# Triangular inverse of the RWKV chunks: 32x32 block transposes on VectorE in place of a second product on TensorE, and four level masks on GpSimd

### What is the reference?

```python
def step(state, inp):
    r_t, w_t, k_t, v_t, kk_t, ka_t = inp
    sa = jnp.einsum('dbhij,dbhj->dbhi', state, -kk_t)
    state = (state * w_t[..., None, :] + sa[..., :, None] * ka_t[..., None, :]
             + v_t[..., :, None] * k_t[..., None, :])
    y = jnp.einsum('dbhij,dbhj->dbhi', state, r_t)
    return state, y

state0 = jnp.zeros((2, B, H, N, N), f32)
_, ys = lax.scan(step, state0, xs)
```

```python
p = h @ w_in[l]
y_rwkv = rwkv7_bidir(z_rwkv, ...)
y_attn = axial_gqa(q, k, v, q_norm_w[l], k_norm_w[l])
x = x + jnp.concatenate([y_rwkv, y_attn], axis=-1) @ w_out[l]
h2 = rmsnorm(x, norm2_w[l])
x = x + peer_ffn(h2, w_pq[l], sub_keys[l], u_tab[l], v_tab[l])
```

### Which lines change?

The product for the inverse (`m_mm`) and the one that began it (`n0_ready`) are gone from TensorE, and ScalarE's copies of them too. The inverse is now written by VectorE: `V.transpose` transposes every 32x32 block of its operand where it stands, and as long as the inverse has blocks of at most 32x32 on the diagonal, that is the transpose of the whole. At the start of a chunk it reads MT in SBUF (128x512); in levels 0 to 3 it reads the product for the transposed inverse in PSUM, in two halves of 128x256, and ScalarE's copy of each half waits for it. The level masks 2 to 5 of each chunk are computed by GpSimd, no longer by VectorE; masks 4 and 5 wait until the slot that they overwrite has been read. TensorE waits for VectorE's pair products by halves in level 0.

```diff
--- before.py
+++ after.py
@@ -314,9 +314,9 @@
         L_ready, e_ready, e_used, prep_done = sem("logdecay_ready"), sem("decay_ready"), sem("decay_used"), sem("prep_done")
         ws_ready, w_done = sem("pair_products_ready"), sem("pair_products_masked")
         bt_ready, bt_copied, vt_ready, vt_copied = sem("bg_transposed"), sem("bg_copied"), sem("v_transposed"), sem("v_copied")
-        t_done, nt0, n0_ready, n0_done = sem("level_masked"), sem("inverseT_begun"), sem("inverse_begun"), sem("inverse_begun_copied")
+        t_done, nt0, n0_done = sem("level_masked"), sem("inverseT_begun"), sem("inverse_begun_turned")
         x_ready, yt_done = sem("level_product"), sem("level_factor")
-        m_mm, mt_mm, mc_done, mt_done = sem("inverse_ready"), sem("inverseT_ready"), sem("inverse_copied"), sem("inverseT_copied")
+        mt_mm, mc_done, mt_done = sem("inverseT_ready"), sem("inverse_turned"), sem("inverseT_copied")
         sp_done, r_ready, rs_done, u_ready, u_done = sem("state_decayed"), sem("rhs_ready"), sem("rhs_copied"), sem("u_ready"), sem("u_copied")
         dl_ready, ym_ready, bd_done = sem("state_sums"), sem("out_sums"), sem("state_done")
         v2_ready, v2_copied = sem("v2_ready"), sem("v2_copied")
@@ -726,15 +726,10 @@
                     else:
                         act.wait_ge(bt_ready, 2 * g + n)
                         S_.activation(BGt[:, 4 * j:4 * j + 4], ps[:, 4 + j, :].rearrange("p (c t) -> p c t", t=P), ACT.Copy).then_inc(bt_copied, 1)
-                for j in range(2):
-                    act.wait_ge(n0_ready, 2 * g + j + 1)
-                    S_.activation(Mc[:, 4 * j:4 * j + 4], ps[:, j, 0:T].rearrange("p (c t) -> p c t", t=HD), ACT.Copy).then_inc(n0_done, 1)
                 for l in range(5):
-                    if l < 4:
-                        for j in range(2):
-                            act.wait_ge(m_mm, 8 * g + 2 * l + j + 1)
-                            S_.activation(Mc[:, 4 * j:4 * j + 4], ps[:, 2 + j, 0:T].rearrange("p (c t) -> p c t", t=HD), ACT.Copy).then_inc(mc_done, 1)
                     for j in range(2):
+                        if l < 4:
+                            act.wait_ge(mc_done, 8 * g + 2 * l + j + 1)
                         act.wait_ge(mt_mm, 10 * g + 2 * l + j + 1)
                         S_.activation(MT[:, 4 * j:4 * j + 4], ps[:, 4 + j, 0:T].rearrange("p (c t) -> p c t", t=HD), ACT.Copy).then_inc(mt_done, 1)
                     attention(g, l)
@@ -816,6 +811,15 @@
             pool.wait_ge(prep_done, 2)
             G_.memset(WW[0:64, :, :, 0:CK], 0.0).then_inc(ww0, 1)
             G_.memset(UV[0:64], 0.0).then_inc(uv0, 1)
+            for g in range(5):
+                pool.wait_ge(tp_done, g + 1)
+                pool.wait_ge(t_done, 6 * g + 2)
+                for l in range(2, 6):
+                    if l == 4:
+                        pool.wait_ge(nt0, g + 1)
+                    if l == 5:
+                        pool.wait_ge(x_ready, 10 * g + 2)
+                    G_.tensor_tensor(TR[:, l % LEVELS_HELD], Tp, lev[:, l].unsqueeze(1).to_broadcast([P, 8, HD]), ALU.mult).then_inc(t_done, 1)
             pool.wait_ge(t_done, 30)
             for e in range(2 * SLOTS):
                 table, j = gather(e)
@@ -1358,6 +1362,8 @@
                     v.wait_ge(ww0, 1)
                 v.wait_ge(t_done, 6 * g + 1)
                 V.tensor_tensor(MT, idc.unsqueeze(1).to_broadcast([P, 8, HD]), TR[:, 0], ALU.subtract).then_inc(nt0, 1)
+                v.wait_ge(nt0, g + 1)
+                V.transpose(flat(Mc), flat(MT)).then_inc(n0_done, 1)
                 for pair_half in range(2):
                     v.wait_ge(ws_ready, 2 * g + pair_half + 1)
                     pairs = slice(4 * pair_half, 4 * pair_half + 4)
@@ -1366,7 +1372,6 @@
                         if mine:
                             V.tensor_tensor(WW[:, pairs, odd, CK:CK + TO], product[:, :, CK:CK + TO], wmask[:, slot, CK:CK + TO].unsqueeze(1).to_broadcast([P, 4, TO]), ALU.mult)
                         V.tensor_tensor(WW[64:128, pairs, odd, 0:CK], product[64:128, :, 0:CK], wmask[64:128, slot, 0:CK].unsqueeze(1).to_broadcast([64, 4, CK]), ALU.mult).then_inc(w_done, 1)
-                level_mask(g, 2)
                 if 1 <= g < 4:
                     state_sum(g - 1)
                 for l in range(5):
@@ -1376,8 +1381,10 @@
                         v.wait_ge(x_ready, 10 * g + 2 * l + j + 1)
                         x = ps[:, j, 0:T].rearrange("p (c t) -> p c t", t=HD)
                         V.tensor_tensor(Yc[:, 4 * j:4 * j + 4], idc.unsqueeze(1).to_broadcast([P, 4, HD]), x, ALU.subtract).then_inc(yt_done, 1)
-                    if l < 3:
-                        level_mask(g, l + 3)
+                    if l < 4:
+                        for j in range(2):
+                            v.wait_ge(mt_mm, 10 * g + 2 * l + j + 1)
+                            V.transpose(flat(Mc[:, 4 * j:4 * j + 4]), ps[:, 4 + j, 0:T]).then_inc(mc_done, 1)
                     if l == 2 and not mine:
                         decay_spread(g)
                     if l == 3 and not mine:
@@ -1896,31 +1903,21 @@
                     if c % 4 == 3:
                         ins.then_inc(signal, 1)
 
-                pe.wait_ge(nt0, g + 1)
-                for c in range(8):
-                    if c % 4 == 0:
-                        pe.wait_ge(w_done, 4 * g + c // 2 + 1)
-                    by_head(ps[:, c // 4], MT[:, c], idc, c, n0_ready)
+                pe.wait_ge(n0_done, g + 1)
                 for l in range(5):
                     pe.wait_ge(t_done, 6 * g + l + 2)
                     for c in range(8):
                         if c % 4 == 0:
                             if l == 0:
-                                pe.wait_ge(n0_done, 2 * g + c // 4 + 1)
+                                pe.wait_ge(w_done, 4 * g + c // 2 + 1)
                             else:
                                 pe.wait_ge(mc_done, 8 * g + 2 * (l - 1) + c // 4 + 1)
                         by_head(ps[:, c // 4], TR[:, (l + 1) % LEVELS_HELD, c], Mc[:, c], c, x_ready)
                     attention(g, l)
                     for c in range(8):
-                        if c % 4 == 0 and l:
-                            pe.wait_ge(mt_done, 10 * g + 2 * (l - 1) + c // 4 + 1)
-                        if l < 4:
-                            if c % 4 == 0:
-                                pe.wait_ge(yt_done, 10 * g + 2 * l + c // 4 + 1)
-                                pe.wait_ge(w_done, 4 * g + 4)
-                            by_head(ps[:, 2 + c // 4], MT[:, c], Yc[:, c], c, m_mm)
-                    for c in range(8):
                         if c % 4 == 0:
+                            if l:
+                                pe.wait_ge(mt_done, 10 * g + 2 * (l - 1) + c // 4 + 1)
                             pe.wait_ge(yt_done, 10 * g + 2 * l + c // 4 + 1)
                             if l == 0:
                                 pe.wait_ge(bt_copied, 2 * g + 2)
```

### What does the profiler show before the change?

The page is one execution under the profiler, slowest core; times in us unless marked ns, Lnnn a source line. Parts: engine busy times, 40 slices in busy tenths (PEclk is TensorE's granted clock), DMA queues, the critical chain, the costliest instruction groups (busy, mean ns, idle before and its releaser), DMA issues.

```text
span 1654.5 us, 34187 instructions; the slowest of 8 cores (1637.2 to 1654.5 us)
## 1 busy us (share of the span) xinstructions
PE 1461.5 (88%) x15070; PEld 1212.8 (73%) x15070; DVE 932.3 (56%) x1349; ACT 678.1 (41%) x968; POOL 124.7 (8%) x137
## 2 busy tenths in 40 slices
PE   7999999999999999999999999998998988823223
PEld 6888888888888888888888888886688867300000
DVE  5555686666565556644445544767767633254443
ACT  4444644455555555544434444466344423100000
POOL 0000000220000000000000000000000000034421
PEclk9999999999999999999999999999999987755555
DMA  6865554666666666666668876747760262799997
GB/s 206 264 200 178 168 165 155 215 202 195 203 204 203 197 201 203 201 207 198 202 230 260 257 235 201 233 165 252 249 209 3 92 231 104 280 322 344 336 343 284
DMA packets 83380, 355.64 MB, mean 215 GB/s; under 512 B 9248, under 2 KB 9632, under 8 KB 70560
## 3 DMA queue, kind: packets, MB, share of 16 engines
q1 hardware_dynamic: 72720, 282.12, 53.3%
q0 software_dynamic: 9216, 67.11, 11.8%
q10 hardware_dynamic: 1296, 4.21, 0.8%
HBM read 353.15 MB, written 0.26 MB: 214 GB/s over the span
## 4 chain that ended last, share of the span: by engine, by line
PE 79%; DMA 11%; DVE 6%; issue 2%; ACT 1%; POOL 1%; SPq 0%; POOLq 0%; ACTq 0%; DVEq 0%
PE ps L1574 21%; PE ps L1576 21%; PE ps L1575 21%; DMA arena<-in_u_tab,arena 5%; PE ps L1895 4%; DMA arena<-in_v_tab,arena 3%; PE ps L1821 2%; PE ps L1572 1%; DMA arena<-in_w_narrow 1%; DVE arena L1498 1%; DVE sring L844 1%; POOL arena L827 1%; PE ps L2040 1%; PE ps L1682 1%; DMA xT<-in_x 1%
## 5 line engine op out<-in xcount | busy, mean ns | idle before, releaser
L844 DVE TENSOR_TENSOR sring<-wring,sring 128x1024 bf16<-128x1024 f32 x418 | 510.8, 1227 | 463.4 <-ACT sring L511 462.7
L511 ACT ACTIVATE sring<-wring 128x1024 bf16<-128x1024 f32 x418 | 438.5, 1052 | 397.5 <-PE ps L1576 373.1
L1574 PE MATMUL ps<-hbuf,sring 128*128 128x256 bf16 x2064 | 562.9, 273 | 2.3 <-DVE aux L1194 1.3
L1576 PE MATMUL ps<-hbuf,sring 128*128 128x256 bf16 x2064 | 562.6, 273 | 0.0
L1575 PE MATMUL ps<-hbuf,sring 128*128 128x256 bf16 x2064 | 562.6, 273 | 0.0
L1574 PE MATMUL ps<-arena,sring 128*128 128x256 bf16 x1280 | 348.9, 273 | 0.0
L1575 PE MATMUL ps<-arena,sring 128*128 128x256 bf16 x1280 | 348.9, 273 | 0.0
L1576 PE MATMUL ps<-arena,sring 128*128 128x256 bf16 x1280 | 348.9, 273 | 0.0
L1574 PEld LDWEIGHTS ps<-hbuf,sring 128*128 128x128 bf16 x2064 | 201.9, 98 | 43.1 <-issue 13.8
L1576 PEld LDWEIGHTS ps<-hbuf,sring 128*128 128x128 bf16 x2064 | 202.0, 98 | 23.4
L1575 PEld LDWEIGHTS ps<-hbuf,sring 128*128 128x128 bf16 x2064 | 202.0, 98 | 23.2
(11 more groups left out here) (408 smaller groups left out, 1123.1 us busy)
## 6 DMA issues: line engine op xcount, KB each, us to landing
wring<-in_w_in SPq DMA_DIRECT2D x136, 512.0 KB, 4.3
wring<-in_mlp_in SPq DMA_DIRECT2D x128, 512.0 KB, 4.2
wring<-in_mlp_out SPq DMA_DIRECT2D x128, 512.0 KB, 4.3
arena<-in_w_narrow SPq DMA_DIRECT2D x36, 512.0 KB, 6.7
wring<-in_w_out SPq DMA_DIRECT2D x32, 512.0 KB, 4.2
wring<-in_w_tail SPq DMA_DIRECT2D x8, 1024.0 KB, 10.5
arena<-in_w_tail SPq DMA_DIRECT2D x8, 1024.0 KB, 6.5
hbuf<-in_w_tail SPq DMA_DIRECT2D x7, 1024.0 KB, 12.8
```

What stands on the lines that cost most here:

```text
L511: S_.activation(sv[:, n % RING, 0], wv[:, n % RING], ACT.Copy).then_inc(hi_done, 1)
L844: V.tensor_tensor(sv[:, n % RING, 1], wv[:, n % RING], sv[:, n % RING, 0], ALU.subtract).then_inc(lo_done, 1)
L1574: mm(out, sv[:, b % RING, 0, k], hi(kt)[:, at], start=first, stop=False)
L1576: ins = mm(out, sv[:, b % RING, 1, k], hi(kt)[:, at], start=False, stop=last)
```

### What were the times without the change?

| | before |
| --- | --- |
| median of 3 runs, us | 1658.21 (1655.03 to 1659.87) |
| profiled execution, its own time, us | 1656.35 |
| its span on the slowest core, us | 1654.5 |
| spans of the 8 cores, us | 1637.2 to 1654.5 |
| mean granted TensorE clock of the cores | 0.922 to 0.934 |
| TensorE busy, whole span | 1461.5 us (88%) |
| VectorE busy, whole span | 932.3 us (56%) |
| ScalarE busy, whole span | 678.1 us (41%) |
| GpSimd busy, whole span | 124.7 us (8%) |
| recurrence with the inverses: first and last product of L1895 | 1224.0 and 1392.2 us |

### What was predicted before the run?

TensorE's order of work was taken to set the time most often at 1224 to 1392 us. Twelve levels give 7 us, four lose 6, beginnings give 4, fetches 2: sum 7 us, so 1651 us, range 1641 to 1661.

### Faster or slower?

The edit hardly moved the run time (-0.4%).

The changed kernel took 1650.82 us (median of 7 runs) against 1656.98 us before (median of 7 on the same chip): a ratio of 0.996, 95% interval 0.9948 to 0.9971. On a second chip, timed again beside one of the experiments, the ratio was 0.9945 (0.9932 to 0.9958). So it is faster by about 6 us, or 0.4 to 0.55%.

A forecast was written before the change was run, and what follows sets the result against it.

The forecast's parts named there:

- A level that TensorE leads: Inverse levels where TensorE sets the time: saved product gives 1.0 us, bubble costs about 0.4, net 0.6; twelve give 7 us.
- The levels that VectorE leads: About four inverse levels: VectorE's other work starts about 2 us later, less the moved 0.69 us mask; 6 us lost.
- four neutral ones: Four of the 20 inverse levels, expected neither to gain nor to lose time.
- Chunk 3: The loaded fourth chunk: net 0.6 us in a TensorE-led level, and perhaps 2 us from fewer instructions to fetch.
- The beginnings of the chunks: Start of the inverse, 32 products: about 1 us per chunk where TensorE leads, little where VectorE's masks lead; together 4 us.
- GpSimd's masks: Four masks moved to GpSimd: about 1.6 us for a mask, four of them ahead of their use.
- fetches: Fewer instructions to fetch in the loaded fourth chunk may give 2 us.

### Why was the prediction right in its sum and wrong in its parts?

The forecast was 1651 us, from a gain of 7 us; the kernel took 1650.82 us, 6.2 less than before. The cause of the gain is TensorE's time in the last two of the five chunks, which became 8.7 us shorter while the first three became 3.9 us longer. With as many products that nobody reads put back into those two chunks, the two grew from 58.0 to 67.6 us and the kernel from 1652.3 to 1657.7 us, nearly to the 1659.7 us of the kernel before on that chip; the span of the median core (the middle one of the 8) went from 1644.0 to 1651.5 us, fully back to the 1651.6 of the kernel before. Moving the masks alone gave a ratio of 0.9988 (0.9973 to 1.0002). In the first three chunks the change costs time: with the transposes in the last two alone the median core took 1640.1 us, 3.9 less than with them in all five, though the time of the slowest core, at 1651.1 us and a ratio of 0.9947, does not show it.

- **A level that TensorE leads: held.** The forecast said a bubble of 0.4 us for a product of 1.0 saved, net 0.6. In chunk 4 a level fell from 3.95 to 3.41 us at the same clock, net 0.54, and with the product's time put back beside the transposes it took 4.34, so the product is worth 0.93 and the bubble is 0.39. (The forecast's 1.0 came from products of 36 ns, read at a granted clock of 0.81; at 1.00 they take 31.) One transpose of 128x256 from PSUM took 0.45 us against the 0.42 assumed. The Trainium skill, "VectorE: DVE Perf Modes", section "The three transpose paths", says that VectorE transposes within 32x32 blocks only; the kernel fits that, as it asks for the inverse only until its blocks are 32x32.
- **The levels that VectorE leads: the sign held, the count failed.** The forecast counted four of the 20 levels, 6 us lost, and four neutral ones (its own terms, 2 us less a mask of 0.69, give 1.3 a level and 5 in all). In the 12 level steps of chunks 0 to 2, the medians of the cores show seven that became longer, by 0.6, 1.1, 0.7, 2.6, 1.8, 0.9 and 0.7 us (8.4 together), five that became shorter (3.7 together) and none neutral. The mechanism is that of the forecast: VectorE's attention work used to start after the factor, beside TensorE's products, and now starts after a product and two transposes. In a level of chunk 0 it used to start as the factor ended and now starts 1.8 us later (1239.72 to 1241.49 on one core), TensorE's wait for the next factor grew from 2.01 to 3.73 us on that core, and the level went from 5.08 to 6.19 us in the median. A part of the longest ones is the clock, below: the level that had gone from 4.6 to 7.2 us took 5.8 in a second execution of the same kernel.
- **The clock: missed.** The forecast's terms held the waits and nothing for TensorE's clock. In core 2, TensorE waited 3.73 us for VectorE in chunk 0, and the next 32 products took 1.97 us where they take 1.15 at full clock; from there to the right-hand sides the profile's table of stretches gives this (us, busy time of each engine, then the granted clock, here 0.50, which is 1.2 GHz):

```profile
1246.05:1248.02 1.97, 1.97 (x34) 1.85 (x35) 1.25 (x3) 0.38 (x1) 0.00 (x0) 0.50 0.03 8
1248.02:1251.69 3.67, 3.67 (x67) 3.55 (x68) 0.00 (x0) 0.77 (x2) 0.00 (x0) 0.50 0.00 0
```

  Behind the last factor of chunk 0 the granted clock was 0.66 in the median of the cores, and 1.00 before the change. The Trainium skill, "TensorE: Matmul & The Clock Gate", section "What's actually happening", says that the clock follows how busy TensorE has been of late; the trace agrees, with the granted clock at 0.50 after the wait of 3.73 us and, with the waits filled, at 1.00 in the median. With products that nobody reads in the waits, chunks 0 and 1 fell from 59.4 to 55.6 us, and chunks 0 to 2 took 81.2 us, as long as before the change (81.1). So the clock cost some 3.8 us that no term of the forecast held. The longer levels did not cancel among themselves: what made up for them was the shorter beginnings (1.7 us in the three chunks) and, in chunk 1, a wait of 1.3 us behind the last factor that every core had before and none has after. This is shown by the chunks' lengths in the trace; the kernel's time with the filling, at 0.9941 (0.992 to 0.9961), does not resolve it.
- **Chunk 3: under-sized.** The forecast gave it 0.6 us a level and 2 us for fewer instructions to fetch. It fell by 6.2 us. TensorE's busy time there fell from 31.7 to 26.8 us, its "issue" waits from 5.7 to 3.45, and its waits for VectorE rose from 0.8 to 1.8: medians of the cores that add up to the 6.2. The fall in busy time is that of the 160 removed products at 31 ns each, 5.0 us, with almost nothing given back: only the waits for VectorE grew, by 1.0. That the "issue" waits are instructions fetched late while weights arrive fits their places, which are the same few points of the program on nearly every core, but it was only argued: with the products put back they rose by 0.5 us and not by 2, and with the masks alone moved they were 7.1 us.
- **The beginnings of the chunks: over-sized.** Forecast 4 us, measured 2.7 (1.1, 0.3, 0.3, 0.3 and 0.7). VectorE now transposes for 0.71 us ahead of its masking of the pair products, and the mask that used to stand behind is gone. With the masks back on VectorE each beginning took 0.6 to 0.7 us more, 3.2 together: here the moved mask made the gain, and not the removed product.
- **GpSimd's masks: held.** Forecast 1.6 us each and ahead of their use; measured 1.49 in the mean, and TensorE waited 0.2 us for one of them.

So the sum came out right because parts offset each other, which is luck. The forecast's levels, fetches and beginnings gave 1, 2 and 4 us. By the medians of the cores the levels gave 3.7 us (of which chunk 3 alone 5.8), the beginnings 2.7, and the parts behind the last factors cost 2.7, 1.9 of it in chunk 0, where the clock had fallen. (Medians of parts do not quite add up: the five chunks as wholes became 4.8 us shorter.) The stretch from the last right-hand sides to the first gather became 2.3 us shorter (46.9 to 44.6) in this execution, but in a second one of the same kernel it took 46.4, so it is not shown to be the change's doing.

One difference looks like a loss and need not be one. From the first gather to the end the profile shows 209.6 us before and 212.9 after, which would give back half of the gain. But the profiled execution of the kernel before was a short one: its median core took 1646.0 us, where 36 other executions of that kernel on two chips took 1649.0 to 1655.8. In the other profiled executions this stretch took 213.7 to 215.1 us, whether the masks alone were moved, the products' time was back, or the kernel was the changed one again. No second profile of the kernel before exists to settle it, and what sets the length of this stretch was not tried.

### What carries over to other kernels?

Before work is moved from one engine to another in a loop that several engines pass around, take each pass by itself: where the source engine leads, the work's length is saved less the new hop (here 0.93 less 0.39 us a level); where the receiving engine leads, everything that stood beside the source engine's work is pushed back behind it. A length of TensorE's idle time that the change opens has a second price, its clock for what follows. Make the change only in the passes that the source engine leads: here the median core took 1640.1 us with the transposes in the last two chunks, and 1644.0 us with them in all five.

### What did the runs show of the hardware?

- Added products made a stretch shorter: with 336 products (at 31 ns some 10 us of TensorE's time) in TensorE's waits in chunks 0 and 1, these took 3.8 us less. The median granted clock was 1.0 in both and not 0.89 and 0.88, and 32 products of 64x256 took 1.93 us and not up to 3.38.
- The half clock does not double small products: 32 of 64x64 took 1.97 us at a granted clock of 0.50 and 1.15 at 1.00.
- A GpSimd mask of 128x512 took 1.26 us at the shortest and 2.33 at the longest, and VectorE's operation of the same size from two SBUF operands, 0.69 us by itself, took 1.36 to 1.75 us in one chunk of five on every core, with masks in work beside it; with the masks on VectorE it was never over 0.69. In the kernel with the transposes in the last two chunks alone, it took 0.68 us on the four cores where no mask ran beside it, and 0.92 to 1.55 on the four where one did. VectorE's factors, which have one operand in PSUM, kept their 0.42 us.
